# Sample attention: the score chunks wait for the key pages that they read

**Profile.** How to read it: one execution, slowest core, us unless ns; L and a number is a source line. 1 busy time by engine, 2 the same in 40 slices (tenths; PEclk the granted TensorE clock), 3 DMA queues, 4 the chain that set the end, 5 groups by cost and what they waited for, 6 DMA issues and landing times.

```text
span 695.1 us, 10925 instructions
## 1 busy us (share of the span) xinstructions
PE 604.1 (87%) x3948; PEld 390.5 (56%) x3948; DVE 267.1 (38%) x566; ACT 158.5 (23%) x321; POOL 104.5 (15%) x189
## 2 busy tenths in 40 slices
PE   6999999997997789899999889898998777777674
PEld 5777677455666577665554546566565443444331
DVE  1562259318555555544735661111011000000267
ACT  2001452125235344341000111111111111111122
POOL 6000000012104343500100012121121111110100
PEclk9999999999999999999999899999999999999997
DMA  9630301328107889950498959999999999999683
GB/s 252 212 104 20 121 1 36 116 91 318 62 1 246 321 295 384 394 196 1 171 425 346 397 223 370 420 415 417 414 416 417 417 419 414 417 417 411 236 300 124
DMA packets 57135, 186.93 MB, mean 269 GB/s; under 512 B 10643, under 2 KB 14739, under 8 KB 48386
## 3 DMA queue, kind: packets, MB, share of 16 engines
q1 hardware_dynamic: 43440, 151.44, 56.4%
q0 software_dynamic: 11328, 29.01, 11.3%
q10 hardware_dynamic: 2322, 5.90, 2.1%
HBM read 176.80 MB, written 18.42 MB: 281 GB/s over the span
## 4 chain that ended last, share of the span: by engine, by line
PE 67%; SPq 12%; DMA 6%; DVE 6%; issue 5%; ACT 3%; ACTq 0%; POOLq 0%; DVEq 0%
PE ps L755 12%; PE ps L1081 10%; PE ps L1005 6%; PE ps L1104 6%; SPq L410 4%; PE ps L804 4%; PE ps L769 4%; PE ps L876 4%; DMA arena<-in_w_down_e_dram 4%; SPq L406 3%; PE ps L888 2%; SPq L407 2%; PE ps L912 2%; PE ps L958 2%; PE ps L1031 2%
## 5 line engine op out<-in xcount | busy, mean ns | idle before, releaser
L1081 PE MATMUL ps<-arena 128*64 128x256 f32 x1088 | 122.5, 380 | 17.8 <-DMA arena<-in_w_up_e_dram 17.0
L1081 PEld LDWEIGHTS ps<-arena 128*64 128x64 f32 x1088 | 87.8, 137 | 57.3 <-DMA arena<-in_w_up_e_dram 18.5
L1802 DVE TENSOR_TENSOR arena<-ps,arena 128x128 f32<-128x128 f32 x34 | 9.9, 291 | 203.9 <-ACT arena L1347 203.9
L755 PE MATMUL ps<-arena 128*128 128x288 f32 x352 | 85.9, 407 | 0.1
L1104 PE MATMUL ps<-arena 128*64 128x512 f32 x272 | 62.1, 597 | 23.2 <-DMA arena<-in_w_down_e_dram 10.9
L755 PEld LDWEIGHTS ps<-arena 128*128 128x128 f32 x352 | 66.7, 190 | 18.8 <-issue 0.5
L1104 PEld LDWEIGHTS ps<-arena 128*64 128x64 f32 x272 | 21.5, 136 | 52.9 <-issue 52.9
L547 POOL DMA_DIRECT2D arena<-in_cache_v_dram x64 | 34.6, 541 | 60.4 <-issue 37.8
L655 POOL DMA_INDIRECT y_rows<-arena x17 | 17.2, 1012 | 171.4 <-ACT arena L1354 154.9
L1005 PE MATMUL ps<-arena 128*128 128x512 f32 x96 | 42.7, 596 | 0.0
L876 PE MATMUL ps<-arena 128*128 128x128 f32 x256 | 36.2, 280 | 2.9 <-ACT arena L1284 2.1
(11 more groups left out here) (322 smaller groups left out, 772.8 us busy)
## 6 DMA issues: line engine op xcount, KB each, us to landing
arena<-in_w_gate_e_dram SPq DMA_DIRECT2D x34, 1024.0 KB, 16.3
arena<-in_w_up_e_dram SPq DMA_DIRECT2D x34, 1024.0 KB, 23.6
arena<-in_w_down_e_dram SPq DMA_DIRECT2D x34, 1024.0 KB, 24.7
arena<-in_cache_k_dram SPq DMA_DIRECT2D x64, 256.0 KB, 7.7
arena<-in_cache_v_dram POOLq DMA_DIRECT2D x64, 256.0 KB, 6.6
arena<-in_w_in_dram SPq DMA_DIRECT2D x4, 2048.0 KB, 8.4
arena<-in_w_out_dram SPq DMA_DIRECT2D x2, 2048.0 KB, 15.9
x_rows<-arena ACTq DMA_DIRECT2D x8, 512.0 KB, 8.8
```

The lines of the kernel that those rows point to most:

```text
L755: last = mm(ps[:, b + h, 0:HALF], win[n % 2][:, k, m * P:(m + 1) * P], xT[:, k, h * HALF:(h + 1) * HALF], start=k == 0, stop=k == KD - 1)
L1081: last = mm(ps[fh * 64:fh * 64 + 64, u, 0:256], xTm[:, k, u * CAP:(u + 1) * CAP], gu[:, :, k, fh * P:(fh + 1) * P], start=k == 0, stop=k = ...
```

**Old kernel.**

| | before |
|---|---|
| time, median of 3 runs | 701.0 us (700.97 to 701.17) |
| the profiled execution: its time, its span | 696.74 us, 695.1 us |
| granted TensorE clock, mean of the span | 0.984 |
| TensorE busy (matmul) | 604.1 us, 87% |
| VectorE busy | 267.1 us, 38% |
| ScalarE busy | 158.5 us, 23% |
| load of a key page, issue to landing, median | 7.7 us |
| load of a value page, issue to landing, median | 6.6 us |
| data moved, mean over the span | 269 GB/s |

**Task.**

```python
def _attn_sample(q, k_new, v_new, k_past, v_past, lam):
    scale = QK_DIM ** -0.5
    s_past = jnp.einsum('bqhmd,bkhmd->bhmqk', q, k_past).astype(F32) * scale
    s_new = jnp.einsum('bqhmd,bkhmd->bhmqk', q, k_new).astype(F32) * scale
    s_new = jnp.where(causal, s_new, -jnp.inf)
    w = _diff_weights(jnp.concatenate([s_past, s_new], axis=-1), lam)
    return (jnp.einsum('bhqk,bkhv->bqhv', w[..., :P], v_past.astype(F32))
            + jnp.einsum('bhqk,bkhv->bqhv', w[..., P:], v_new.astype(F32)))
```

**Modification.** The two waits for the copied pages move from the head of the function into the loop over the chunks, behind the waits for the exponential and the constants. The counts that they wait for become those of the pages that a chunk reads: `s_ktc[0]` counts ScalarE's copies (pages 0, 2, 4, 6), `s_ktc[1]` VectorE's (1, 3, 5, 7).

```diff
             def sample_scores(b):
                 pe.wait_ge(s_qc, b + 1)
-                pe.wait_ge(s_ktc[0], 4 * b + 4)
-                pe.wait_ge(s_ktc[1], 4 * b + 4)
-
                 pe.wait_ge(s_exs, b)
                 pe.wait_ge(s_cst, 3)
                 for c in range(3):
+                    pe.wait_ge(s_ktc[0], 4 * b + (2, 3, 4)[c])
+                    pe.wait_ge(s_ktc[1], 4 * b + (1, 3, 4)[c])
                     for h in range(NH):
                         last = mm(ps[32 * h:32 * h + 32, c, 0:384], qcur[:, h, :], kT[:, h, c * 384:(c + 1) * 384], start=True, stop=True)
                 last.then_inc(s_sc, 1)
```

**Effect.** Faster: a run takes 0.73% less time than it did.

| | before | after |
|---|---|---|
| first comparison: median of 5 runs each | 701.0 us (698.91 to 701.23) | 694.07 us (693.89 to 696.7) |
| its ratio, 95% interval | | 0.9927 (0.991 to 0.9943) |
| second comparison, another occasion: medians of 25 and 4 runs | 699.14 us (697.29 to 701.1) | 692.05 us (689.96 to 693.01) |
| its ratio, 95% interval | | 0.9893 (0.9869 to 0.9918) |
| span of the profiled execution | 695.1 us | 692.2 us |

The kernel is faster. Applied to the medians before, the intervals of the ratios are 4.0 to 6.3 us and 5.7 to 9.2 us; they overlap between 5.7 and 6.3 us. The medians lie 6.9 and 7.1 us apart, the two profiled spans only 2.9 us, and the trace has to explain that too.

A forecast was written before the change was run, and what follows sets the result against it. TensorE was taken to set the pace where the change acts, idling before the score matmuls. Gains of 4.2 us in six sequences and 1.05 us in the first sum to 5.2 us: 695.8 us, range 694.4 to 697.6.

The forecast's parts named there:

- The gap: TensorE's idle time before the score matmuls: of 0.74 us all but some hundredths goes, 0.70 x 6 = 4.2 us.
- The first sequence: Scores held from 227.52 to 228.60 us by the copy and what follows: two chunks cover the copy, 1.05 us gained.
- The second sequence gains nothing of its own: Second sequence of the sample stage: its scores wait for something else, so it gains nothing.
- Keys still come in time: Key pages, requested 21 us before use against about 8 us landing, are still found with a period 0.7 us shorter.
- What follows shifts along: Softmax starts from the end of its scores, and the expert stage from the sample stage's end; both move with it.
- The way to the other side: Four more waits in each of eight score blocks cost 3.4 us, late keys take the gain: 704.4 us; slower 0.02.

**Why the prediction was right, and where its sizes were off.**

**The main cause.** The gain comes from starting each sequence's first two score chunks while VectorE still copies the last key page. Before, the scores waited for all eight pages: TensorE stood still for some 0.74 us in each of six sequences, in one of them from the end of the product ahead of the scores (270.08 us) to the start of the scores (270.82 us), with the copy of page 7 ending at 270.61 us in between. After, this idle time is gone and a sequence takes 9.66 us and not 10.48 us. The whole sample stage fell from 83.0 us, the same in two profiles, to 76.9 us, or to 77.7 us where keys came late. That it is the split by pages, and not the place of the waits, was shown by moving the unsplit waits to the same place: 699.66 us against 699.14 us before, with an idle gap of 0.68 us ahead of the scores. That the chunks cover the copy was shown by doubling the copy: 5.8 us of added VectorE work cost 2.2 us in the stage.

**The gap, forecast at 0.70 us in six sequences, 4.2 us in all.** Right in its mechanism, mis-sized by a little: a period fell by 0.82 us. The gap of 0.74 us closed to nothing, without the few hundredths that had been kept back, and the scores now begin 0.07 us before the matmul ahead of them has ended (the 24 matmuls themselves take 2.14 us in both kernels). Six of these are 4.9 us.

**The first sequence, forecast at 1.05 us.** There the scores had waited 1.09 us for the copy and what follows it, with no product ahead of them. From the stage's first transposes in the chain to the end of the first scores it was 7.34 us and became 6.18 us: 1.16 us. Sum with the six periods 6.1 us, against the 5.2 us of the forecast; the stage measured 6.1 us where nothing else intervened.

**The second sequence gains nothing of its own.** Right: ahead of its scores TensorE waits for VectorE's norm, 1.3 us before and after.

**Keys still come in time.** This step failed in one of two profiles: the transposes of the last sequence waited 0.71 us for their keys. The forecast compared a median landing time of 8 us with a lead of 21 us, two periods. But the transposes wait for all eight pages of a sequence, so that the slowest page counts, and the lead runs from the last of the eight requests: 17.8 us in the first profile after. The slowest of all key pages landed in 14.4 us before and in 18.5 and 17.4 us in the two profiles after; only the 18.5 us were too long. The landing times grew with the load: the DMA engines were already busy for 0.95 of the time from 245 to 285 us, and a period shorter by 8% asks for as much more per microsecond; after the change the share was 1.00. The last three sets of key pages then took 7.6, 9.1 and 12.1 us to land in the median, against 7.6, 8.1 and 8.9 us before; in the second profile after, the last set took 10.2 us. With half of the value pages left out the last set took 4.9 us and nothing waited.

**What follows shifts along.** Right: the stage ended 4.47 us earlier and the last requests for gate weights went out 4.56 us earlier in the first pair of profiles.

**The way to the other side, that the additional waits cost TensorE time.** It did not come about: four more waits in each score block left no idle time, and in the second sequence, where no gap stood ahead of the scores in either kernel, they take 2.07 us in the chain before and after. The Trainium skill, page "TensorE: Matmul & The Clock Gate", section "Architectural detail: the array is 16× 32×32, not 1× 128×128", gives TensorE a queue of 64 instructions. That such a queue hides fulfilled waits while it still holds work is a guess; the trace agrees with it in so far as waits cost 0.1 us a sequence where the engine stood still behind them and nothing where it did not.

**The time.** The forecast was 695.8 us, 5.2 us under before, with a range from 694.4 us. The median of 694.07 us lies 0.3 us below that range, while the ratio of all runs, 0.9927, applied to 701.0 us gives 695.9 us. The distance between the two lies within the run-to-run spread of either kernel, 698.91 to 701.23 us and 693.89 to 696.7 us; the three runs that were known to the forecast, 700.97 to 701.17 us, did not show it. Profiles of both kernels show one source of it: stretches of low granted clock that come and go. Ahead of the sample stage alone they moved its start between 223.0 and 225.3 us, and 32 matmuls of the last pair of experts took 3.67 us in one profile and 5.36 us in another. Taken pairwise, the first profiles (spans 2.9 us apart) are 0.82 us lost ahead of the stage, 5.29 us gained in the stage, 1.57 us lost behind it; the second (7.6 us apart) are 1.16, 6.12 and 0.3 us gained. Only the middle terms belong to the change. That the first profile shows 5.29 us in the stage, so near the 5.2 us of the forecast, is luck: the gain was 0.9 us larger than forecast, and the late keys, which the forecast had ruled out, took 0.8 us of it back. Why the clock falls in one execution and not in another stays open, as does whether it alone makes up the difference between 6.1 us in the trace and some 7 us between the medians: the mean clock of a run does not settle its time, since runs of the kernel before with a mean of 0.970 took between 699.14 and 701.1 us.

**What to carry to other kernels.**

Where a consumer is a loop over chunks, let each chunk wait for its own producers: the first chunks then cover the last producer's copy, as long as that copy and the time from its end to the start of the chunk that needs it (some 0.2 us here) are shorter than the chunks ahead. When a gap is labelled with no releaser, look for the engine that ended just before it; fulfilled waits behind the decisive one can hide it. And before shortening a period that is fed by loads, compare bytes per period with what the stage receives, and the slowest landing time of a set with the lead, not the median: the next limit may be only some per cent away.

**What the runs showed of the hardware.**

Loads of value pages into 64 instead of 128 partitions moved fewer bytes in the same DMA time: from 245 to 285 us 259 GB/s at a DMA share of 1.01, against 361 GB/s at 1.00 with whole pages. The last key pages landed after 12.2 us in the median, no sooner than with whole pages (12.1 us). Leaving out four of the eight value pages of a sequence, which is the same number of bytes, took the share to 0.91 and the landing to 4.9 us. The Trainium skill, page "SBUF — State Buffer", section "Door 1: The DMA port swizzle (why `[64,N]` ≈ `[32,N]`)", says that DMA bandwidth depends on how many of 16 ports the partitions reach, and that one bit of the partition number, the one worth 64, chooses between two ports; partitions 0 to 63 then reach half of them. The trace agrees in direction; no run here loaded the same half pages into partitions that reach all the ports.

TensorE's clock fell where its work had thinned out, in some executions and not in others. In the second profile of the kernel before it was busy for 2.06 of the 5.00 us from 158 us on, the granted clock was 0.82 there and 0.72 in the 9 us that followed, and 16 matmuls of the projection of the gates took 5.70 us that took 4.15 us at the full clock. In the first profile of the same kernel it was busy for 2.15 of these 5.00 us, and in the kernel with half of the value pages left out for 2.07, and the clock stayed at 1.00, so that the busy time alone does not tell which of the two will come. Nor do the waits: two stood in this stretch, of 1.48 and 1.46 us where the clock fell, of 1.47 and 1.46 us where it did not. The Trainium skill, page "TensorE: Matmul & The Clock Gate", section "HAM oscillation — how this bites in real kernels", tells of a kernel whose wait for a transfer in every tile lets the array's clock fall each time; the trace agrees that it falls behind waits, here for ScalarE and VectorE, with the numbers above, and shows that it need not.
